# One block for output projection, router, shared expert, routing and expert loop, with 37 expert turns

## What was changed

The block of projection and routing and the block of the expert loop become one, without a barrier between them. The order of TensorE's work is written out: transposes and logits of a tile stand between the projections of later tiles; the shared expert is computed on transposed tokens in two parts of 256 and 288 columns, so that its hidden values need no transposes; its last parts stand between counting, ordering and the first lists. The sample tile's two projection halves go to different column groups. The norm takes Sqrt and a reciprocal in place of Ln and Exp, with two operations less on VectorE. The two best of a group come from max and min over all groups at once in place of 40 calls, and running counts from one scan in place of 12 shifted adds and copies. Loads of the third and later experts wait for `order_saved`. Only experts 0 and 1 are fixed, 10 ranks take a whole turn, and there are 37 turns. Buffers are placed anew, and the second norm's weights are loaded in the last block.

```diff
-FIXED, HEAVY, LIGHT = 4, 12, 64
+FIXED, HEAVY, LIGHT = 2, 10, 64
-TURNS = [(0,), (1,), PAIRS[0], (2,), PAIRS[1], (3,), PAIRS[2]]
+TURNS = [(0,), (1,)] + PAIRS[0:3]
...
-        block_ctx.close()
-        end_block()
...
# SyncE, one stream in place of two
+            for i in range(FIXED):
                 load_gate_up(sp, i, bass.ds(RANKS[i], 1))
                 load_down(sp, i, bass.ds(RANKS[i], 1))
...
+            sp.wait_ge(s_up_banked, 4)
+            sp.wait_ge(order_saved, 1)
+            for i in range(FIXED, NE):
                 which = bass.ds(sp.value_load(order[0:1, RANKS[i]:RANKS[i] + 1], min_val=0, max_val=NE - 1), 1)
...
# TensorE
+            project(0, 0)
+            project(0, 1)
+            project(1, 0)
+            project(1, 1)
+            turn_rows(0)
+            project(2, 0)
+            logits(0)
+            turn_rows(1)
+            project(2, 1)
+            logits(1)
+            project(3, 0)
+            turn_rows(2)
+            project(3, 1)
+            logits(2)
+            project_sample()
+            turn_rows(3)
+            pe.wait_ge(sh_in, 48)
+            shared_in(0, 0, 0)
+            logits(3)
+            shared_in(0, 0, 1)
+            turn_rows(4)
+            pe.wait_ge(res_ready, 10)
+            shared_in(0, 1, 0)
+            logits(4)
+            shared_in(0, 1, 1)
+            pe.wait_ge(x1t_ready, 2 * NTILE)
+            shared_in(1, 0, 0)
+            shared_in(1, 0, 1)
+            pe.wait_ge(mask_ready, len(BATCHES) + 1)
...
+            last.then_inc(pos_banked, 1)
...
+            last.then_inc(cnt_banked, 1)
+            pe.wait_ge(s_sg_ready, 2)
+            pe.wait_ge(s_h_ready, 2)
+            shared_in(1, 1, 0)
+            shared_in(1, 1, 1)
+            make_list(0)
+            shared_down(0)
+            pe.wait_ge(s_sg_ready, 4)
+            shared_down(1)
+            pe.wait_ge(perm_ready, 2)
+            mm(banks[6][0:1, 384:448], rank64[0:NE, 2 * NE + 1:2 * NE + 2], rk[2][0:NE], start=True, stop=True)
+            mm(banks[6][:, 448:512], ones[0:NE, :], rk[3][0:NE], start=True, stop=True).then_inc(order_banked, 1)
+            make_list(1)
+            pe.wait_ge(s_h_ready, 4)
+            shared_down(2)
+            make_list(2)
+            shared_down(3)
+            shared_down(4)
+            pe.wait_ge(s_y_added, 2 * NTILE)
             turn(0)
...
# VectorE, norm
-                step(V.tensor_scalar(x1[0:n, t], x1[0:n, t], lnst[0:n, 0:1], lnst[0:n, 3:4], ALU.subtract, ALU.mult))
-                step(V.tensor_tensor(x1[0:n, t], x1[0:n, t], lnw[0:n, gain], ALU.mult))
-                step(V.tensor_tensor(x1[0:n, t], x1[0:n, t], lnw[0:n, gain + 1], ALU.add), done)
+                step(V.reciprocal(lnst[0:n, 2:3], lnst[0:n, 3:4]))
+                step(V.scalar_tensor_tensor(x1[0:n, t], x1[0:n, t], lnst[0:n, 0:1], lnw[0:n, 0], ALU.subtract, ALU.mult))
+                step(V.scalar_tensor_tensor(x1[0:n, t], x1[0:n, t], lnst[0:n, 2:3], lnw[0:n, 1], ALU.mult, ALU.add), x1_ready)
...
# VectorE, routing
-            for t in range(NTILE):
-                for g in range(G):
-                    last = V.max(m8[:, t, g], sel_[:, t, g * 8:g * 8 + 8])
-                    step(last)
+                step(V.tensor_tensor(hi4, eight[:, :, 0:4], eight[:, :, 4:8], ALU.max))
+                step(V.tensor_tensor(lo4, eight[:, :, 0:4], eight[:, :, 4:8], ALU.min))
...
-            for n in range(6):
-                sh = 1 << n
-                step(V.tensor_copy(pre2[:, :, 0:sh], pre[:, :, 0:sh]))
-                step(V.tensor_tensor(pre2[:, :, sh:], pre[:, :, sh:], pre[:, :, 0:NE - sh], ALU.add))
-                pre, pre2 = pre2, pre
+                step(V.tensor_tensor_scan(out[:, a:b].rearrange("p t e -> p (t e)"), runs[:, a:b].rearrange("p t e -> p (t e)"),
+                                          v[:, a:b].rearrange("p t e -> p (t e)"), 0.0, ALU.mult, ALU.add))
...
# last block
+            for n, name in enumerate(("ln2_g", "ln2_b")):
+                sp.dma_start(lnw[:, n], io[name].to_broadcast([P, D])).then_inc(w_in, 16)
```

More of the change, by code:

```diff
@@ L118, in shape_constants @@
     c["tokens"] = np.stack([t + 1, t * TOP_K], 2).reshape(P, NTILE * 2).astype(f)
-    c["slots"] = np.broadcast_to(i, (P, P)).astype(f)
+    c["slots"] = np.broadcast_to(i + 1, (P, P)).astype(f)
+    c["runs"] = np.broadcast_to(np.arange(NTILE * NE) % NE != 0, (P, NTILE * NE)).astype(f)
     e = np.arange(NE)
@@ L412, in build @@
         x1 = d(NTILE, D)
-        lnw = d(4, D)
+        lnw = d(2, D)
         R = d(NTILE, 3, NE)
@@ L416, in build @@
         slots = d(P)
+        capb = d(NE)
         bnst = d(2, 6)
         lnst = d(4)
-        capb = d(NE)
+        rsel = [d(NTILE, 6), d(NTILE, 6)]
+        lgate = d(5, 1)
+        lempty = d(5, 2)
         keep_d = d.at
-        wout = [v[:, 0:KD // 2 * D].rearrange("p (k n) -> p k n", n=D) for v in flat]
+        early_gu = [d(2 * KD * DE), d(2 * KD * DE)]
+        early_down = d(2 * D)
+        x1T = d(KD, NTOK)
+        shgu = d(KD, 2 * DE)
+        shd = d(2, D)
+        hsT = d(2, NTOK)
         wr = d(KD, NE)
@@ L425, in build @@
         before8 = d(G, G)
-        rt = [d(NTILE, NE) for _ in range(6)]
-        m8 = d(NTILE, G, 8)
+        runs = d(NTILE, NE)
         gs = d(NTILE, G)
@@ L431, in build @@
         cnt = d(NTILE)
-        shgu = d(KD, 2 * DE)
-        shd = d(2, D)
-        shs = [d(DE) for _ in range(3)]
         rank64 = d(2 * NE + 2)
@@ L437, in build @@
         rcol = [d(1) for _ in range(3)]
[L438 to L458, removed]
+        assert d.at <= ARENA, d.at
+        wout = [v[:, 0:KD // 2 * D].rearrange("p (k n) -> p k n", n=D) for v in flat]
+        kv_flat = kvt.rearrange("p t c -> p (t c)")
+        hT_flat = hT.rearrange("p k n -> p (k n)")
+        rt = [kv_flat[:, 2 * D + n * NTILE * NE:2 * D + (n + 1) * NTILE * NE].rearrange("p (t e) -> p t e", e=NE) for n in range(6)]
+        xg = [hT_flat[:, n * D:(n + 1) * D] for n in range(3)]
+        onehot = [hT_flat[:, 3 * D + n * NTILE * P:3 * D + (n + 1) * NTILE * P].rearrange("p (t s) -> p t s", s=P) for n in range(2)]
+        xgT = kv_flat[:, 2 * D:3 * D].rearrange("p (k n) -> p k n", k=KD)
+        sg = kv_flat[:, 3 * D:3 * D + DE]
+        hid = kv_flat[:, 3 * D + DE:3 * D + 2 * DE]
+        hidT = kv_flat[:, 3 * D + 2 * DE:3 * D + 3 * DE].rearrange("p (f n) -> p f n", f=2)
+        shgu_flat = shgu.rearrange("p k n -> p (k n)")
+        ewgu = early_gu + [flat[1][:, 0:2 * KD * DE], x1T.rearrange("p k n -> p (k n)")[:, 0:2 * KD * DE], flat[0][:, 0:2 * KD * DE]]
         ewgu = [v.rearrange("p (m k n) -> p m k n", m=2, k=KD) for v in ewgu]
+        ewd = [early_down, kv_flat[:, 0:2 * D], shgu_flat[:, 0:2 * D], shgu_flat[:, 2 * D:], lnw.rearrange("p a d -> p (a d)")]
         ewd = [v.rearrange("p (f n) -> p f n", f=2) for v in ewd]
+        ys = [shd[:, n] for n in range(2)]
         d.at = keep_d
@@ L2189, in _ @@
[L2189 to L2254, removed]
@@ L2433, in build, with logit_bank @@
         NTURN = len(TURNS)
+        SPLIT = 2 * P
+        PARTS = (slice(0, SPLIT), slice(SPLIT, NTOK))
+        GATE_BANK, UP_BANK = ((2, 3), (4, 5)), ((0, 1), (2, 3))
+        DOWN_BANK = ((0, 1), (4, 5))
+        BATCHES = ((0, NTILE),)
+        def logit_bank(t):
+            return banks[6] if t < 3 else banks[7]
         def columns(t):
@@ L2448, in _ @@
         def _(sp):
-            early = [i for i in range(2, EBUF) if RANKS[i] < FIXED]
-            for i in early:
+            sp.dma_start(x1[:, 0:4, :], io["x_prompt"][0].rearrange("(t p) d -> p t d", p=P)).then_inc(d_in, 16)
+            sp.dma_start(x1[0:NS_TOK, 4, :], io["x_sample"].rearrange("b t d -> (b t) d")).then_inc(d_in, 16)
+            for n, name in enumerate(("ln1_g", "ln1_b")):
+                sp.dma_start(lnw[:, n], io[name].to_broadcast([P, D])).then_inc(d_in, 16)
+            sp.dma_start(wr, io["w_router"][0].rearrange("(k p) n -> p k n", p=P)).then_inc(r_in, 16)
+            sp.dma_start(brow, io["b_router"].to_broadcast([P, NE])).then_inc(r_in, 16)
+            sp.dma_start(before8, io["before8"].rearrange("p (a b) -> p a b", a=G)).then_inc(r_in, 16)
+            sp.dma_start(tokens, io["tokens"].rearrange("p (t c) -> p t c", c=2)).then_inc(r_in, 16)
+            sp.dma_start(slots, io["slots"]).then_inc(r_in, 16)
+            sp.dma_start(runs, io["runs"].rearrange("p (t e) -> p t e", e=NE)).then_inc(r_in, 16)
+            sp.dma_start(rank64, io["rank64"]).then_inc(r_in, 16)
+            sp.dma_start(shgu[:, :, 0:DE], io["w_sh_gate"][0].rearrange("(k p) n -> p k n", p=P)).then_inc(sh_in, 16)
+            sp.dma_start(shgu[:, :, DE:], io["w_sh_up"][0].rearrange("(k p) n -> p k n", p=P)).then_inc(sh_in, 16)
+            sp.dma_start(shd, io["w_sh_down"][0].rearrange("(k p) n -> p k n", p=P)).then_inc(sh_in, 16)
+            for i in range(FIXED):
                 load_gate_up(sp, i, bass.ds(RANKS[i], 1))
                 load_down(sp, i, bass.ds(RANKS[i], 1))
```

(222 more changed lines are left out.)

191 lines of the change are left out of this document (55 added, 136 removed).

## The program it belongs to

```python
xp = _layer_norm(ALPHA * xp + hp @ w_out, ln1_g, ln1_b)           # the same for xs
xp = _layer_norm(ALPHA * xp + _moe_ffn(xp, ...), ln2_g, ln2_b)    # the same for xs

def _moe_ffn(xt, ...):                       # 64 experts of width 256, 6 for each token
    scores = sigmoid(xt @ w_router)
    sel = scores + b_router
    grp_score = sum of the two best sel in each of 8 groups of 8; the best 4 groups stay
    idx = top_k(sel in those groups, 6)
    wts = scores[idx] / sum(scores[idx]) * 2.5
    routed = sum over idx of wts * ((silu(x @ w_gate[e]) * (x @ w_up[e])) @ w_down[e])
    shared = (silu(xt @ ws_gate) * (xt @ ws_up)) @ ws_down
    return routed + shared
```

## The kernel as it stood

| | before |
|---|---|
| median of 3 runs | 2313.07 us |
| profiled execution, own time | 2300.54 us |
| its span | 2298.3 us |
| PE busy | 1894.2 us (82%) |
| DVE busy | 845.0 us (37%) |
| ACT busy | 573.2 us (25%) |
| DMA issues of expert weights, 1024 KB each | 64 each of gate, up and down |
| bytes moved in the span | 353.78 MB, mean 154 GB/s |

### Its profile

The page is one execution under the profiler, slowest core; times in us unless marked ns, Lnnn a source line. Parts: engine busy times, 40 slices in busy tenths (PEclk is TensorE's granted clock), DMA queues, the critical chain, the costliest instruction groups (busy, mean ns, idle before and its releaser), DMA issues. The chain is left out here.

```text
span 2298.3 us, 27505 instructions
## 1 busy us (share of the span) xinstructions
PE 1894.2 (82%) x10502; PEld 1285.4 (56%) x10502; DVE 845.0 (37%) x1954; ACT 573.2 (25%) x1298; POOL 327.0 (14%) x362
## 2 busy tenths in 40 slices
PE   7599999998998667999988888984799888898820
PEld 4277777777777566888766655351544334343300
DVE  0034345345345411016688552414322222222128
ACT  1121331331322301026567532210011111111111
POOL 0001001011011011003245260000111111111000
PEclk9799999999999858989899998987699999999965
DMA  2521211211110007305200366400699999999834
GB/s 102 175 66 29 57 49 29 54 39 42 48 32 9 21 0 172 87 17 180 77 2 1 111 214 222 178 3 0 247 378 415 420 419 407 415 394 405 348 134 158
DMA packets 159890, 353.78 MB, mean 154 GB/s; under 512 B 36680, under 2 KB 114032, under 8 KB 134384
## 3 DMA queue, kind: packets, MB, share of 16 engines
q1 hardware_dynamic: 139600, 291.71, 34.7%
q0 software_dynamic: 20160, 60.31, 7.4%
HBM read 333.45 MB, written 35.79 MB: 161 GB/s over the span
## 5 line engine op out<-in xcount | busy, mean ns | idle before, releaser
L718 PE MATMUL bank<-xT,arena 128*128 128x272 f32 x1280 | 325.9, 406 | 1.8 <-DMA arena<-in_w_in 1.2
L718 PEld LDWEIGHTS bank<-xT,arena 128*128 128x128 f32 x1280 | 243.1, 197 | 48.6 <-DMA arena<-in_w_in 1.4
L2529 PE MATMUL bank<-arena 128*64 128x512 f32 (+1 forms) x624 | 247.4, 639 | 25.5 <-issue 24.6
L2529 PEld LDWEIGHTS bank<-arena 128*64 128x64 f32 (+1 forms) x624 | 80.2, 156 | 135.1 <-issue 135.1
L1053 POOL TENSOR_TENSOR arena<-arena 128x512 f32<-128x512 f32 x48 | 52.3, 1090 | 634.3 <-DVE arena L1155 434.6
L2556 PE MATMUL bank<-arena 128*64 128x512 f32 (+1 forms) x408 | 131.8, 598 | 2.4 <-issue 1.9
L1389 PE MATMUL bank<-xT,arena 128*128 128x272 f32 x512 | 120.0, 398 | 13.1 <-DMA arena<-in_w_in 13.1
L2625 DVE SCALAR_TENSOR_TENSOR arena<-arena,bank 128x256 f32<-128x256 f32 x38 | 18.3, 480 | 276.9 <-ACT arena L2573 276.9
L1389 PEld LDWEIGHTS bank<-xT,arena 128*128 128x128 f32 x512 | 98.9, 193 | 34.0 <-DMA arena<-in_w_in 13.3
L2529 PE MATMUL bank<-hT,arena 128*64 128x512 f32 (+1 forms) x208 | 102.4, 650 | 12.4 <-issue 12.4
L2529 PE MATMUL bank<-xT,arena 128*64 128x512 f32 (+1 forms) x192 | 89.0, 618 | 9.6 <-issue 9.6
(11 more groups left out here) (507 smaller groups left out, 3322.5 us busy)
## 6 DMA issues: line engine op xcount, KB each, us to landing
arena<-in_w_exp_down SPq DMA_DIRECT2D x51, 1024.0 KB, 24.5
arena<-in_w_exp_gate SPq DMA_DIRECT2D x39, 1024.0 KB, 12.2
arena<-in_w_exp_up SPq DMA_DIRECT2D x39, 1024.0 KB, 26.6
arena<-in_w_in SPq DMA_DIRECT2D x48, 512.0 KB, 4.1
kvt<-in_w_exp_down SPq DMA_DIRECT2D x13, 1024.0 KB, 26.4
hT<-in_w_exp_gate SPq DMA_DIRECT2D x13, 1024.0 KB, 12.4
hT<-in_w_exp_up SPq DMA_DIRECT2D x13, 1024.0 KB, 26.7
xT<-in_w_exp_gate SPq DMA_DIRECT2D x12, 1024.0 KB, 11.6
```

Source lines behind the costliest of these rows:

```text
L718: last = mm(banks[2 * (i % 2) + half][:, 0:HALF], wh[blk % RING][:, k, :], xT[:, k, half * HALF:(half + 1) * HALF], start=(k == 0), stop=( ...
L2529: last = mm(banks[2 + 4 * (t % 2)][cols, :], xgT[:, k, cols], ewgu[i % EBUF][:, :, k], start=(k == 0), stop=(k == KD - 1))
```

## Timing with the edit

Faster: a run takes 3.2% less time than it did.

The changed kernel takes 2237.12 us, the median of 4 runs (2231.94 to 2241.3), against 2310.98 us (2305.09 to 2314.68, 4 runs): a ratio of 0.9682, 95% interval 0.9651 to 0.9712. That is 73.9 us less, where 52 were forecast, and 2.9 us under the predicted range.

The account below looks back on a forecast made before the run. The prediction took the expert loop to be held by its weight loads on the DMA engines. Loads starting 55 us sooner, with about 3 us coming back, gave -52 us, from 2313 to 2261 us, range 2240 to 2278.

Parts of the forecast that it names:

- The loads start 55 us sooner: Expert loop: loads from the third expert on start near 1566 us, 55 us sooner than near 1621.
- the forecast of 147 us for the new stretch: From the projection's start to the saved expert order: 113 us of TensorE work, less 7, plus 18 and 23.
- The part estimated for the wait for the mask, counting and ordering: Before the expert loop: waiting for the mask, counting and ordering take 23 us.
- Transposes, logits and the first list: TensorE's work ahead of the saved expert order: these three take 18 us.
- Projection, shared inputs and two tiles of the down product: TensorE's work ahead of the saved order: 113 us, less 7 if the sample halves overlap.
- The end follows the moment at which the order of experts is saved.: Expert loop: weight loads hold it, so fewer VectorE operations count only as far as they bring the order forward.
- 37 turns in place of 38 gain little.: Expert loop: still 62 experts to load, so one turn fewer gains little where DMA is the limit.
- About 3 us come back from the second norm's weights.: Last block: loading these weights ahead of its first rows costs about 3 us.
- The way to the other side: Expert loop: an expert with over 64 tokens among the pairs runs the overflow block, over 4200 us; chance of slower 0.03.

## Afterwards

### Why the prediction was right about the direction and wrong about the size

The main cause of the gain of 73.9 us in the medians (2310.98 to 2237.12 us) is that the expert loop begins some 70 us sooner and then runs as it did. Counted in one profile of each kernel from the first DMA issue of the projection's block, the end comes at 810.8 us in place of 880.7, the first turn at 150.5 in place of 221.1, and the first loads at 134.3 in place of 206.3. From the first turn to the end both kernels take the same: 659.6 us before, 660.3 after. TensorE had been idle for 53.9 us ahead of that first turn, above all while VectorE worked out the routing (26.9 us with 0.01 us of matmuls), and is idle for 7.6 us now.

**"The loads start 55 us sooner."** This is the term that was mis-sized: it measured 72.0 us, and TensorE's first turn came 70.6 us sooner where some 57 were forecast. The prediction read 202 us from the start of the projection to the loads of the kernel before, taking them at 1621 us; they are issued at 1623.9, and the block begins at 1417.6, which makes 206.3 and accounts for 4.3 us. The other 12.7 us lie in the forecast of 147 us for the new stretch, which took 134.3. The part estimated for the wait for the mask, counting and ordering was 23 us and took 16.3 (4.4 + 9.9 + 2.0). Transposes, logits and the first list, put at 18, were busy for 14.8. These two estimates, made without a row, hold 9.9 of the 12.7 us. Projection, shared inputs and two tiles of the down product, put at 106, had the remaining 103.2. Here two errors met: the shared inputs, put at 31, were busy for 32.9, and a sum of the busy times of groups (108.0 us for these three) is longer than the stretch, as the end of one group of matmuls overlaps the beginning of the next.

What makes up the gain was told apart only in part. With the shared expert done ahead of the routing again, the stretch from the projection to the end was 16.2 us longer; with VectorE's former routing operations, 9.8 us; with lists, gathers and loads held until the shared expert was added, 8.9 us. The first and the last overlap, since in both the shared expert is finished ahead of the lists, and no run took all three back; even added up they make 34.9 of 69.9 us. So about half of the gain was not isolated: the new order of projection, transposes and logits, the shared expert's new shape, the shorter norm and the missing barrier were not tried one by one. From the traces, and so argued and not shown, some 28 us of the gain lie here: the projection is busy for 68 us where it was for 75.1, as the halves of the 32 sample tokens now overlap (32 matmuls in 7.2 us); transposes and logits are busy for 13.6 us in place of a stretch of 24.0; the shared expert's matmuls are busy for 52.6 us where its old stage took 63.1, with transposes and waits inside.

**"The end follows the moment at which the order of experts is saved."** This step failed as a rule, though it came to little here, as both starts moved alike. With the loads alone held back by 17.2 us (they waited for the shared expert to be added), the end came only 5.0 us later. With TensorE alone held back by 12.0 us (16 matmuls more ahead of the first turn), it came 8.3 us later, where the prediction's reasoning gives none. The reading that led to it, DMA at a share of 1.01 and TensorE at 176 of 200 us busy, was right for the long middle of the loop and wrong for its first turns. There five buffers are full, the next load waits for the first turn to free one (21.1 us in the changed kernel, and 33.1 with TensorE held back), and the DMA engines stand at 0.78 and 0.82 in the second and third 20 us. A delay of the loads is partly swallowed by that idle time; a delay of TensorE adds to it. A loss there is not made up later, since the DMA engines are then the limit.

The idle time of the DMA engines in the first 80 us from the first load (80 us less their busy share) puts numbers to this. A hundredth of the share is 0.8 us. The last four columns are differences to the changed kernel, in us:

| kernel | DMA share | idle | loads start | idle, change | start + idle | end, measured |
|---|---|---|---|---|---|---|
| changed | 0.88 | 9.6 | | | | |
| before | 0.89 | 8.8 | +72.0 | -0.8 | +71.2 | +69.9 |
| loads held back | 1.00 | 0.0 | +17.2 | -9.6 | +7.6 | +5.0 |
| TensorE held back | 0.74 | 20.8 | -1.9 | +11.2 | +9.3 | +8.3 |
| lists and loads behind the shared expert | 0.96 | 3.2 | +15.4 | -6.4 | +9.0 | +8.9 |
| former routing operations | 0.89 | 8.8 | +7.2 | -0.8 | +6.4 | +9.8 |
| shared expert ahead of the routing | 0.98 | 1.6 | +22.0 | -8.0 | +14.0 | +16.2 |
| 38 turns | 0.89 | 8.8 | -2.5 | -0.8 | -3.3 | +0.4 |

So in place of "the end follows the loads" the runs show: the end follows the start of the loads plus the time that the DMA engines then stand idle in the first turns. That comes within 4 us in all seven, where the start of the loads alone misses by up to 12. What the last 4 us are stays open, with one profile of each kernel.

On the rate of those transfers, the Trainium skill, page "DMA: Bandwidth & Descriptors", section "Where 436 GB/s comes from", derives 435.2 GB/s from the 16 ports of the on-chip memory. The same section gives about 358 GB/s of the HBM side as what binds transfers between HBM and the on-chip memory. The 410 to 421 GB/s of this loop's windows lie just below the first figure and above the second, so the second did not bind in this kernel on one core.

**"37 turns in place of 38 gain little."** Right: with the 38 turns of before in the new kernel the end came at 811.2 us, against 810.8.

**"About 3 us come back from the second norm's weights."** Right in size: from the last block's first DMA issue to the end it took 86.1 us in place of 83.0; the cause was not isolated.

**The way to the other side**, a list of over 64 tokens that makes the overflow block run, did not come about: from the last turn's scatter to the last block's first DMA issue it takes 13.0 us, as against 12.6 before.

### What to carry to other kernels

Where a loop's average shows one limit, its first turns can have another; what decides the value of an earlier start is which wait ends last there, and it can be weighed by delaying each side alone. Independent TensorE work (here the shared expert) belongs where another engine holds a serial chain, not ahead of that chain. In an estimate put together from many terms, those without a row deserve the most doubt: two of them made 9.9 of the 12.7 us by which this one took the new stretch too long.

### What the runs showed that had not been expected

- The same instructions ran at different clocks by what stood around them. The logits' matmuls of 128x64 took 394 ns each in the kernel before (line below), in a stretch of 24.0 us where TensorE was busy for 23.2 us and the granted clock 0.58, near the lower of its two levels (1.2 GHz); ahead of that stretch TensorE had waited for 4.6 us. Placed between matmuls of 256 and 512 columns they took 261 ns, in a stretch without a wait and with the clock at 0.97. Likewise in the kernel after: behind the wait of 4.4 us for the mask the counting's small matmuls ran at 0.50 for 10.2 us, and from 1550 to 1560 us, in the shared expert's, the clock was back at 1.00. The Trainium skill, page "TensorE: Matmul & The Clock Gate", part 1, says that the throttled clock is the default and that activity releases it. Both drops behind a wait agree with that; why the clock then stayed low through 24.0 us of small matmuls, these traces do not tell apart.

```profile
L2216 PE MATMUL bank<-arena,xT 128*128 128x64 f32 (+1 forms) x80 | 15.4, 394 | 0.4 <-ACT xT L2271 0.4
```

- Code that was the same in all kernels ended between 1417.6 and 1432.7 us in eight profiles. A difference of whole spans between two profiles (58.9 us here) understates the change by 11 us against stretches counted from a common point (69.9).
- The scan over 320 elements took 824 ns, against 493 ns for an ordinary two-operand pass over as many, and it replaced 13 operations.
